# A weight chunk stored as two halves of 128 rows of 4096 bytes, and fetched in 256 pieces

## The diff under test

The host stores each chunk as two halves one behind the other, each of 128 rows of 4096 bytes: half 0 has the first 1024 columns of every row, half 1 the others. The transfer reads both halves and writes them side by side into the same ring buffer, so a partition's 8192 bytes there are the same as before and come in two pieces of 4096. It is still one transfer for each chunk, on the same queue, with the same wait ahead and the same semaphore behind. The `dt` chunk, half the size, is cut in the same way. No other instruction changes.

```diff
--- before.py
+++ after.py
@@ -31,6 +31,7 @@
 D = 2048
 T = 256
 OWN = T // CORES
+HALF = 2
 FIRST = T - OWN
 TB = T // P
 KD = D // P
@@ -543,7 +544,8 @@
                     if n >= RING:
 
                         sp.wait_ge(used, USED_OF[n - RING])
-                    sp.dma_start(ring[n % RING][:, 0:source.shape[-1]], source).then_inc(full[n % RING], 16)
+                    here = ring[n % RING][:, 0:HALF * source.shape[-1]].rearrange("p (f c) -> p f c", f=HALF)
+                    sp.dma_start(here, source.rearrange("f p c -> p f c")).then_inc(full[n % RING], 16)
 
                 for i in range(4):
                     sp.dma_start(xT[:, 4 * i:4 * i + 4, :], window[:, 4 * i:4 * i + 4, :]).then_inc(x_in[i], 16)
@@ -1514,18 +1516,23 @@
     return c
 
 
+def halved(w):
+
+    return np.ascontiguousarray(np.moveaxis(w.reshape(w.shape[:-1] + (HALF, w.shape[-1] // HALF)), -2, -3))
+
+
 def light_layout(w):
 
     k, n = w.shape
-    return np.ascontiguousarray(w.reshape(k // (KPC * P), KPC, P, n // WIDE, WIDE).transpose(3, 0, 2, 1, 4)
-                                ).reshape(n // WIDE, k // (KPC * P), P, CHUNK)
+    return halved(np.ascontiguousarray(w.reshape(k // (KPC * P), KPC, P, n // WIDE, WIDE).transpose(3, 0, 2, 1, 4)
+                                       ).reshape(n // WIDE, k // (KPC * P), P, CHUNK))
 
 
 def heavy_layout(w, width=P):
 
     k, n = w.shape
-    return np.ascontiguousarray(w.reshape(k // P, P, n // width, width).transpose(2, 1, 0, 3)
-                                ).reshape(n // width, P, k // P * width)
+    return halved(np.ascontiguousarray(w.reshape(k // P, P, n // width, width).transpose(2, 1, 0, 3)
+                                       ).reshape(n // width, P, k // P * width))
 
 
 def kernel(x, norm_mix_w, w_in, conv_a_w, ssd_conv_w, ssd_conv_b, ssd_dt_bias, ssd_a_log, ssd_d, ssd_norm_w,
@@ -1536,14 +1543,15 @@
 
     w = np.asarray(w_in)[0]
     cols = lambda at, n: w[:, at:at + n]
-    groups = np.asarray(heavy_layout(cols(COL_XS, SSD_W))).reshape(GROUPS, TPG, P, CHUNK)
-    bm = heavy_layout(cols(COL_BM, GROUPS * P)).reshape(GROUPS, 1, P, CHUNK)
+    chunk = (HALF, P, CHUNK // HALF)
+    groups = np.asarray(heavy_layout(cols(COL_XS, SSD_W))).reshape((GROUPS, TPG) + chunk)
+    bm = heavy_layout(cols(COL_BM, GROUPS * P)).reshape((GROUPS, 1) + chunk)
     stream = {
         "dt": heavy_layout(cols(COL_DT, SSD_HEADS), SSD_HEADS)[0],
         "q": light_layout(cols(COL_B, D)),
-        "k": np.ascontiguousarray(cols(COL_B + D, D).T).reshape(HEADS, 1, P, D),
+        "k": halved(np.ascontiguousarray(cols(COL_B + D, D).T).reshape(HEADS, 1, P, D)),
         "v": heavy_layout(cols(COL_B + 2 * D, D)),
-        "x": np.concatenate([bm, groups], axis=1).reshape(GROUPS * (TPG + 1), P, CHUNK),
+        "x": np.concatenate([bm, groups], axis=1).reshape((GROUPS * (TPG + 1),) + chunk),
         "cm": light_layout(cols(COL_CM, GROUPS * P)),
         "b": light_layout(cols(COL_A, D)),
         "c": light_layout(cols(COL_A + D, D)),
```

## The program it belongs to

```python
def hybrid_mixer(n, w_in, ...):
    u = n @ w_in
    u_a, u_b, u_c, u_g = jnp.split(u, [A_IN, A_IN + B_IN, A_IN + B_IN + SSD_IN], axis=-1)
    y_a = short_conv_mixer(u_a, conv_a_w) @ w_branch_a
    y_b = stick_breaking_attention(u_b) @ w_branch_b
    y_c = mamba2_ssd(u_c, ssd_conv_w, ssd_conv_b, ssd_dt_bias, ssd_a_log, ssd_d, ssd_norm_w) @ w_branch_c
    g_a, g_b, g_c = jnp.split(jax.nn.sigmoid(u_g), 3, axis=-1)
    return (g_a * y_a + g_b * y_b + g_c * y_c) @ w_out
...
h = x + hybrid_mixer(rmsnorm(x, norm_mix_w), w_in, ...)
h = h + peer_ffn(rmsnorm(h, norm_ffn_w), w_query, sub_keys, expert_down, expert_up)
return rmsnorm(h, final_norm_w)
```

## Where the time went without the edit

| | before |
|---|---|
| median of 3 runs | 1255.07 us |
| the profiled execution: its own time | 1238.32 us |
| its span, slowest core | 1236.5 us (cores 1226.5 to 1236.5) |
| TensorE busy | 976.2 us, 79% |
| VectorE, ScalarE, GpSimd busy | 447.3, 303.7, 71.8 us |
| moved | 408.52 MB in 56654 packets, mean 330 GB/s |
| median time from issue to landing of a 1 MB chunk | 10.4 to 20.4 us by weight |
| granted TensorE clock, mean of the slowest core | 0.808 |

### One profiled run, no edit

The page is one execution under the profiler, slowest core; times in us unless marked ns, Lnnn a source line. Parts: engine busy times, 40 slices in busy tenths (PEclk is TensorE's granted clock), DMA queues, the critical chain, the costliest instruction groups (busy, mean ns, idle before and its releaser), DMA issues.

```text
span 1236.5 us, 13792 instructions; the slowest of 8 cores (1226.5 to 1236.5 us)
## 1 busy us (share of the span) xinstructions
PE 976.2 (79%) x5696; PEld 551.0 (45%) x5696; DVE 447.3 (36%) x784; ACT 303.7 (25%) x388; POOL 71.8 (6%) x79
## 2 busy tenths in 40 slices
PE   5897899979999889898988999775666764655555
PEld 2574646546666566566665667231112331110100
DVE  3233323222434455455454555111000034643332
ACT  3223213222523344325343424000000041000000
POOL 0000000000000000000000000000000023432310
PEclk8798998979979989999999999756555595755565
DMA  9999999999969999999999999999999999999997
GB/s 299 309 341 344 329 346 339 333 346 314 344 227 329 342 340 319 338 330 341 340 341 337 343 339 341 344 346 301 342 348 334 342 343 329 343 343 327 341 341 242
DMA packets 56654, 408.52 MB, mean 330 GB/s; under 512 B 6288, under 2 KB 6288, under 8 KB 7312
## 3 DMA queue, kind: packets, MB, share of 16 engines
q1 hardware_dynamic: 47088, 339.50, 81.0%
q0 software_dynamic: 9216, 67.11, 16.0%
q10 hardware_dynamic: 288, 1.03, 0.3%
HBM read 407.35 MB, written 0.26 MB: 330 GB/s over the span
## 4 chain that ended last, share of the span: by engine, by line
PE 46%; DMA 43%; ACT 4%; DVE 4%; issue 3%; POOL 0%; DVEq 0%; POOLq 0%; ACTq 0%; SPq 0%
PE heavy_sum L618 25%; PE front L618 16%; DMA ring<-peer_up,expert_u 11%; DMA ring<-w_x 8%; DMA ring<-w_v 8%; DMA ring<-w_out 5%; PE side L618 5%; DMA ring<-w_brc 4%; ACT w_hi L962 4%; DMA ring<-w_brb 3%; DMA ring<-w_query 2%; DVE xc L1332 1%; DMA ring<-w_q 1%; DMA x_then_values<-window 1%; DVE x_then_values L1084 0%
## 5 line engine op out<-in xcount | busy, mean ns | idle before, releaser
L618 PE MATMUL heavy_sum<-n_parts,w_hi 128*128 128x512 f32 x960 | 260.3, 428 | 59.0 <-ACT w_hi L962 58.9
L618 PEld LDWEIGHTS heavy_sum<-n_parts,w_hi 128*128 128x128 f32 x960 | 194.7, 208 | 110.5 <-issue 68.6
L618 PE MATMUL front<-ring,n_own 128*32 128x512 f32 (+1 forms) x1216 | 181.1, 615 | 20.2 <-DMA ring<-w_z 10.9
L1103 DVE TENSOR_TENSOR w_lo<-ring,w_hi 128x2048 fp32r<-128x2048 f32 x56 | 128.3, 2292 | 158.5 <-ACT w_hi L962 157.7
L962 ACT ACTIVATE w_hi<-ring 128x2048 fp32r<-128x2048 f32 x56 | 106.6, 1904 | 83.2 <-DMA ring<-w_v 55.0
L618 PEld LDWEIGHTS heavy_sum<-n_parts,w_lo 128*128 128x128 f32 x896 | 114.9, 191 | 4.4
L618 PE MATMUL heavy_sum<-n_parts,w_lo 128*128 128x256 f32 x896 | 116.1, 283 | 0.0
L920 ACT ACTIVATE parts<-front 128x512 f32<-128x512 f32 x74 | 43.6, 589 | 258.2 <-PE front L618 258.2
L618 PEld LDWEIGHTS front<-ring,n_own 128*32 128x32 f32 (+1 forms) x1216 | 49.0, 119 | 123.5 <-issue 91.8
L618 PEld LDWEIGHTS front<-constants_sb,parts 128*128 128x128 f32 x464 | 69.0, 227 | 24.0 <-issue 17.8
L618 PE MATMUL front<-ring,z_and_y 128*32 128x512 f32 x256 | 53.1, 936 | 32.7 <-DMA ring<-w_brc 27.2
(11 more groups left out here) (229 smaller groups left out, 724.5 us busy)
## 6 DMA issues: line engine op xcount, KB each, us to landing
ring<-w_x SPq DMA_DIRECT2D x40, 1024.0 KB, 13.9
ring<-w_z SPq DMA_DIRECT2D x32, 1024.0 KB, 15.0
ring<-w_brc SPq DMA_DIRECT2D x32, 1024.0 KB, 19.4
ring<-w_q SPq DMA_DIRECT2D x16, 1024.0 KB, 16.8
ring<-w_v SPq DMA_DIRECT2D x16, 1024.0 KB, 11.8
ring<-w_k SPq DMA_DIRECT2D x16, 1024.0 KB, 13.1
ring<-w_c SPq DMA_DIRECT2D x16, 1024.0 KB, 12.5
ring<-w_hid SPq DMA_DIRECT2D x16, 1024.0 KB, 14.2
```

The lines of the kernel that those rows point to most:

```text
L618: return nc.tensor.matmul(o, l, r, start=start, stop=stop, skip_group_check=True)
L1103: v.tensor_tensor(rest, whole, w_hi[d % 2][:, :].bitcast(F32), ALU.subtract).then_inc(lo_done, 1)
```

## Expected

The prediction took transfers to bound the kernel from the first microseconds to the last gather. It summed 1255 us plus 0 to 5 us to 1256 us, with 1236 to 1281 us holding it eight times in ten.

## Measured

Slower: a run takes 1.4% more time than it did.

The changed kernel takes 1270.26 us (median of 4 runs, 1263.02 to 1272.81) where the kernel before takes 1254.07: a ratio of 1.0144 with a 95% interval of 1.0078 to 1.0210. By the ratio that is about 18 us more, by the two medians 16.2. The profiled execution of the changed kernel took 1268.98 us, its slowest core 1267.2.

What follows compares the result with a forecast made beforehand.

Steps and rivals of the forecast that it cites:

- What bounds the kernel: Whole kernel: transfers bind from first microseconds to last gather, most slices at 327 to 348 GB/s; TensorE close only mid-kernel.
- A 4096-byte piece takes about 195 ns and nothing is added: Weights' queue: bytes alone set the cost, so half of an 8192-byte piece's about 390 ns, adding nothing.
- The sum: Whole kernel: 1255 us plus 0 to 5 us, predicted as 1256 us.
- The central case: Whole kernel: time stays within 1% of before, chance 0.58.
- the case named as the strongest against the forecast: Each engine: unhidden fixed price, 10 ns on 2,560 pieces, 26 us, giving 1281 us; slower by over 1%, chance 0.25.
- Issue stays off the path: SyncE: issue may double to 1.3 us a chunk, still under the 3.1 us in which a chunk is moved.
- Better interleaving in memory: Memory: shorter pieces raise 340 GB/s by a per cent or two, to 1238 us; faster by over 1%, chance 0.17.

## Review

### Why the prediction was right about most of the path and wrong about the piece

**The main cause.** The change makes the kernel 1.4% slower because every added piece costs a DMA engine about 9 ns beside its bytes, and the DMA engines are busy almost from end to end. A row of 8192 bytes takes an engine 386.4 ns in one piece, 395.0 to 396.0 in two (two traces of the changed kernel) and 412.3 in four: 8.6 to 9.6 ns for the first added piece and 8.6 on average for three. The halves add 2,560 pieces to each engine, 8.6 ns x 2,560 = 22 us; measured were 18.1 us (1.0144 of 1254.07) and, in a second set of runs, 18.4 us (1.0148 of 1242.11). With four parts of 2048 bytes the kernel took 1303.2 us, by its ratio of 1.0488 60.6 us more, where 7,680 pieces at 8.6 ns make 66. Both measured losses are a little under the product. The traces offer a reason, not tested: between 250 and 450 us the engines had packets for only 0.95 of the time, so there a price can go into time in which they had none; that share rose from 0.951 to 0.959 with the halves and to 0.964 with the quarters.

**What bounds the kernel: right.** The prediction said that the transfers set the pace from the first microseconds to the last gather. The chain of waits does not settle it, with 46% on TensorE and 43% on transfers; the share of time with packets does, outside the dense middle. Between 60 and 250 us the share of time with packets is 0.999 before and 0.998 after, and the rate falls from 339.2 to 331.0 GB/s. In the gathers, whose rows are 8192 bytes in both kernels, it stays (338.4 and 337.5).

**"A 4096-byte piece takes about 195 ns and nothing is added": wrong, and this is the step that failed.** The 195 was half of the 390 ns that an 8192-byte piece was reckoned to take. It takes 197.5 to 198.0 ns, 4.3 to 4.8 more than half of the 386.4 measured here. The forecast read a limit on bytes from the fact that the gathers cost as much per byte as the weights did. But both had rows of 8192 bytes, so the comparison held the piece's size fixed and could say nothing of a price of the piece. The kernel before does fetch its input window in pieces of 4096 bytes, but in the first microseconds, mixed with other streams, where the rate swings between 116 and 389 GB/s within five microseconds.

On this the Trainium skill, in "DMA: Bandwidth & Descriptors", section "Why small descriptors are slow (HBM only)", names a fixed overhead of about 3 cycles for each packet and 32 bytes of metadata for each operation, and ties the penalty to memory-side transfers. An estimate from its figures, with one packet for each piece and 32 bytes a cycle at the 850 MHz that the same page gives for the fabric, is 4 cycles or 4.7 ns a piece. The runs agree with a fixed price for each piece, and show 8.3 to 9.6 ns, almost twice the estimate.

**The sum.** 1255 us plus 0 to 5, said to be 1256, came out as 1270.26 us. The term left at nothing is the price of the piece, 22 us by the rates. The central case, within 1%, is not what was measured, though the interval of 1.0078 to 1.0210 just reaches into it. What happened is the case named as the strongest against the forecast: a fixed price that is not hidden, guessed, from no row, at 10 ns and 26 us. The range of 1236 to 1281 us holds the result only because its upper end was that case's time. It had a chance of 0.25 and should have had more, since the page before has no other size of data piece in a steady stretch, and so nothing that spoke against such a price. (The 40,960 added pieces of the forecast leave out 128 of the `dt` chunk, which changes nothing.)

**Issue stays off the path: right.** The forecast was that a chunk's issue might go from 0.6 to 0.67 us to 1.3. It went to 1.04 to 1.09 where chunks are issued one behind the other, and from 0.33 to 0.37 where one is issued by itself. SyncE still waits 853 us for buffers, where it had waited 877. With the second half stored 12 KB behind the first, issue at the start was 0.62 to 0.88 us a chunk and the loss the same (1.0152). Only with 512 pieces a chunk does it come near, at 2.81 us for a chunk that is moved in 3.3.

**Better interleaving in memory: no sign of it.** With whole rows of 8192 bytes spread 64 to 320 KB apart the kernel took 1248.11 us against 1242.11, 1.0043 of before (1.0017 to 1.0068). With pieces of 4096 bytes the distance made no difference that these runs can tell: the second half 12 KB behind the first gave 1260.92 us, and 512 KB behind it 1262.06.

**TensorE's clock is not the cause of the lower rate in the first stretch.** In the changed kernel the granted clock between 60 and 250 us was 0.83 on core 0 and 0.94 on core 7. Both moved 331 GB/s in that stretch:

```profile
core 0: us, PE busy (x) PEld busy (x) DVE busy (x) ACT busy (x) POOL busy (x), PEclk, DMA share, GB/s
60.00:250.00 190.00, 184.08 (x1026) 118.55 (x1026) 60.49 (x78) 49.36 (x63) 0.00 (x0) 0.83 0.99 331
```

TensorE was busy for 184 us there and 169 on core 7, and that changed nothing in what was moved. In the dense middle a part of the difference can be the clock's: between 450 and 650 us the means of the eight cores are 0.97 and 336.9 GB/s before, and 0.92 and 328.9, then 0.95 and 331.2, in the changed kernel's two traces.

**What stays open.** The runs show that the price goes with the number of pieces and not with their distance. But in every kernel with shorter pieces, a piece also does not touch the one fetched before it, while in the kernel before all rows of a chunk follow each other. Such a break costs 3.2 ns with whole rows far apart, which does not account for the quarters (25.9 ns for four); a run in which 256 pieces of 4096 bytes touch each other would separate the two, and none was made. The runs don't show where in the engine or on the way to memory it arises, nor why a price per piece comes on top of a rate near 340 GB/s and isn't absorbed by whatever sets that rate. No run was made in which one core of the chip streams alone.

### What to carry to other kernels

When the DMA engines have packets all the time, the number of pieces is a cost of its own: count the pieces that a layout adds on one engine and multiply by some 9 ns (measured here from 8192 down to 2048 bytes, with eight cores loading), and don't look for it in the waits, because it shows as a lower rate at a full share. To read such a price from a trace, compare transfers whose pieces differ in size; two queues with the same piece size can't show it. Where the partition's row is 8192 contiguous bytes in the destination, let it be 8192 contiguous bytes in memory too. Where the rows lie mattered less here, up to 320 KB apart.

### What was not expected of the hardware

- A piece's price is nearly the same from 8192 to 4096 bytes (8.3 to 9.6 ns) and on to 2048 (8.6 ns for each of three added), and this much of it shows at about 340 GB/s a core with eight cores streaming.
- Rows of 8192 bytes that lie 64 to 320 KB apart in memory move at 336.4 GB/s against 339.2 when they follow each other, 3.2 ns a row, or 1.0043 of the kernel's time. Between halves of 4096 bytes that lie 12 KB or 512 KB apart no difference is seen (332.1 and 331.8 GB/s).
- A chunk issued by itself takes SyncE mostly 0.33 us with 128 pieces and 0.37 with 256, and with 512 it can still take 0.37. Issued one behind the other at the start, chunks take 0.60 to 0.67 us, 1.04 to 1.09 and 2.81, and with 256 pieces whose halves lie 12 KB apart only 0.62 to 0.88; the runs don't show why.
